# Hybrid decoder block on eight cores: value units ahead of the key units in the beats, and two moves of the next weights

## The chip, the cores and the metric

The kernel runs on the eight cores of one Trainium2 chip. Each core works by itself on its own inputs; nothing is exchanged. The metric is device time in microseconds (us) of the slowest core, and a run is as long as that core. The hardware profile records one execution; it was taken on core 0, the slowest of the eight.

## What is computed

One layer of a hybrid decoder over 2048 positions of width 1024. The normalised input is projected once and feeds three causal mixers, whose outputs are gated, merged and projected back:

```
h = rms_norm(x, norm_pre)
proj = einsum('bld,dn->bln', h, w_in)
y_a = gdn_branch(...)         # short conv, then the chunked gated delta rule over q, k, v
y_b = diff_attn_branch(...)   # two softmax maps per head, causal, ALiBi
y_c = short_conv_branch(...)
out = sum_b sigmoid(gate_b) * (y_b @ w_branch[b]);  x = x + rms_norm(out @ w_out, norm_post)
...
lower = where(strict, einsum('bhncd,bhnsd->bhncs', k_beta, k) * decay, 0.0)
unit_lower = lower + eye
sol = triangular_solve(unit_lower, rhs)      # per chunk, in gdn_branch
```

A core produces 256 of the 2048 rows (two tiles of 128). For them it needs the keys and values of all positions, so every core computes those four projections (delta keys and values, attention keys and values) in full, and everything else for its own rows alone.

## The kernel before

**Units.** The full-length projections are 16 units, each 128 output channels by 2048 positions. The list `FULL` sets their order: four `k` and four `v` (delta rule), then four `K` (attention keys) and four `V` (attention values). A unit is four blocks of 512 columns; `full_block` computes a block with 8 x 3 matmuls, because each float32 operand is split into a high and a low fp32r part (L1011: high by high, L1012: high by low, L1013: low by high). The weights of a unit, 512 KB, come with `load_wide` on SyncE's queue (SP) into one of two slots, once the unit two before is over; ScalarE (ACT) rounds the high part (`wide_high`), GpSimd (POOL) subtracts the low part (`wide_low`, a `w_r<-w_slot,w_r` row of the trace).

**Beats.** From unit 8 on (`BEAT_UNIT`) the program runs in 32 beats, one block each. Every engine's loop goes through them in the same order, and each queue is strictly in order. A K block goes through five steps: VectorE (DVE) scales it from PSUM into `raw`, ACT copies the rounded part into `stage` (`beat_block`) and stores it, POOL subtracts (`raw<-raw,stage`), ACT stores that too (`beat_low`). A V block needs VectorE's scaling into `stage` and one store.

**What rides on the beats.** In beats 2 to 17, tile c = n - 2 of the delta rule is prepared: SP loads the keys (`kT`) and a decay table (`dec`), TensorE (PE) transposes the keys and forms the Gram product (L1104, L1017), ACT makes `ktok` and the decays, POOL adds a mask to `dec`, VectorE multiplies (`chunk_low`, `dec<-bank,dec`), and SP stores `low_all`. For each tile SP's queue holds in this order: kT, dec, ktok store, low store; `dec` has four buffers, so its load waits until the low store of four tiles earlier has landed.

**The inversions.** The 32x32 diagonal blocks of `lower` are inverted by VectorE in two batches of eight tiles, row by row, in place of the solve (`inverse_rows`, a long run of small multiplies and reductions on `inv_prod` and `inv_Tt`). `INV_FROM` and `INV_BEATS` say from which beat on and over how many beats the rows are spread; after `take_block(n)` VectorE does the group of rows of beat n. Batch 0 runs from beat 13 over 6 beats, batch 1 from 20 over 8. `load_blocks(b)` (L711) brings a batch in, once batch b-1 has been inverted; ACT makes the transpose (`invert_turn`), `store_inverse(b)` stores both (L716, L719). Batch 1 begins (a memset, L1978) only when both stores of batch 0 have landed.

**The end of the beats.** `xo_hi` and `xo_lo` are the own rows' inputs. `xo_hi` lies over `raw`, so ACT writes it once all K stores have landed. VectorE writes `xo_lo` (L2029) in beat 31 once the stores of both inversions have landed (`dve.wait_ge(C["inv_st"], 64)`), since it lies over `inv_prod`. TensorE's own blocks begin when both are written; the delta rule's chunks, attention and the merge follow.

## Time and profile before

| | us |
|---|---|
| median of two runs | 876.37 (874.7 to 878.05) |
| the profiled execution | 876.1 |
| its span on core 0 | 874.3 |
| spans of the eight cores | 859.5 to 874.3 |
| TensorE busy | 813.8 (93%) |
| VectorE busy | 503.5 (58%) |
| GpSimd busy | 363.8 (42%) |
| ScalarE busy | 345.2 (39%) |

The span is from the first to the last instruction. Busy time is that of the engine's own instructions; issuing a DMA, waiting and semaphores are not counted. Time stamps below are us from the start of the span. The beats lie between about 213 and 427.

### The profile page before, as it was taken

The page shows a single profiled execution, that of the slowest core. Times are in us where ns is not written, and L with a number is a line of the kernel's source. Part 1 is how long each engine was busy: PE and PEld are TensorE (multiplying, and loading weights), DVE is VectorE, ACT ScalarE, POOL GpSimd, SP SyncE. Part 2 cuts the span into 40 slices and gives each one's busy share as a digit, 9 for nine tenths or more (in the row PEclk, how much of TensorE's full clock was granted, in tenths as well). Part 3 has the DMA queues.
Part 4 walks back from the last instruction along what each step waited for, and adds up shares of the span by engine and source line. Part 5 has one row for each costly group of instructions (what it writes and reads, how often), then busy time and mean ns, then how long its engine had stood idle before and what let it go on. Part 6 is the DMA issues. An engine that isn't in the chain of part 4 may idle for free.

```text
span 874.3 us, 13456 instructions; the slowest of 8 cores (859.5 to 874.3 us)
## 1 busy us (share of the span) xinstructions
PE 813.8 (93%) x5077; PEld 707.7 (81%) x5077; DVE 503.5 (58%) x910; ACT 345.2 (39%) x671; POOL 363.8 (42%) x221
## 2 busy tenths in 40 slices
PE   4999999999999979989997999999997889999997
PEld 3577888888887867878886999999996778989985
DVE  4892958655321279589552236444831666574894
ACT  5762212110564643401131342433432456556662
POOL 3781110111343432111464656655752575554620
PEclk9999999999999989999998999999999799999999
DMA  7521222124889979651686767767759948744881
GB/s 173 191 98 48 96 97 73 72 74 106 137 233 232 242 189 229 151 145 66 163 223 183 183 191 199 195 169 187 217 134 237 269 137 236 176 127 170 263 285 49
DMA packets 113904, 145.17 MB, mean 166 GB/s; under 512 B 32240, under 2 KB 80560, under 8 KB 110384
## 3 DMA queue, kind: packets, MB, share of 16 engines
q1 hardware_dynamic: 105696, 123.31, 52.3%
q10 hardware_dynamic: 8144, 21.01, 7.6%
q8 instruction: 41, 0.67, 0.4%
q14 instruction: 23, 0.19, 0.1%
HBM read 107.55 MB, written 36.73 MB: 165 GB/s over the span
## 4 chain that ended last, share of the span: by engine, by line
PE 63%; DMA 18%; DVE 7%; SPq 5%; ACT 2%; issue 2%; POOL 2%; DVEq 0%; ACTq 0%; POOLq 0%
PE bank L1011 15%; PE bank L1013 15%; PE bank L1012 15%; DMA low_all<-dec 10%; PE bank L1017 8%; DMA w_slot<-w_own 4%; DVE s_buf L1815 3%; DVE xT_lo L1815 2%; DMA stage<-x_pieces 2%; SPq L711 1%; PE bank L1286 1%; PE bank L1051 1%; POOL w_r L891 1%; PE bank L1238 1%; PE bank L1214 1%
## 5 line engine op out<-in xcount | busy, mean ns | idle before, releaser
L891 POOL TENSOR_TENSOR w_r<-w_slot,w_r 128x1024 fp32r<-128x1024 f32 x68 | 172.4, 2536 | 229.5 <-ACT w_r L1404 226.8
L1011 PE MATMUL bank<-xT_hi,w_r 128*128 128x512 f32 x512 | 206.8, 404 | 15.9 <-DVE xT_lo L1815 11.5
L1013 PE MATMUL bank<-xT_hi,w_r 128*128 128x512 f32 x512 | 202.0, 395 | 0.0
L1012 PE MATMUL bank<-xT_lo,w_r 128*128 128x512 f32 x512 | 201.8, 394 | 0.0
L1011 PE MATMUL bank<-xo_hi,w_r 128*128 128x256 f32 (+1 forms) x448 | 132.6, 296 | 11.1 <-POOL w_r L891 10.4
L1404 ACT ACTIVATE w_r<-w_slot 128x1024 fp32r<-128x1024 f32 (+1 forms) x74 | 74.7, 1029 | 170.6 <-DMA w_slot<-w_full 80.4
L1011 PEld LDWEIGHTS bank<-xT_hi,w_r 128*128 128x128 f32 x512 | 97.8, 191 | 40.3 <-DVE xT_lo L1815 14.2
L1012 PE MATMUL bank<-xo_lo,w_r 128*128 128x256 f32 (+1 forms) x448 | 127.4, 284 | 0.0
L1013 PE MATMUL bank<-xo_hi,w_r 128*128 128x256 f32 (+1 forms) x448 | 127.2, 284 | 0.0
L1013 PEld LDWEIGHTS bank<-xT_hi,w_r 128*128 128x128 f32 x512 | 97.7, 191 | 21.1
L1012 PEld LDWEIGHTS bank<-xT_lo,w_r 128*128 128x128 f32 x512 | 97.9, 191 | 20.6 <-issue 1.0
L1011 PEld LDWEIGHTS bank<-xo_hi,w_r 128*128 128x128 f32 x448 | 85.5, 191 | 13.9 <-POOL w_r L891 11.3
L1012 PEld LDWEIGHTS bank<-xo_lo,w_r 128*128 128x128 f32 x448 | 85.6, 191 | 0.8 <-issue 0.5
L1013 PEld LDWEIGHTS bank<-xo_hi,w_r 128*128 128x128 f32 x448 | 85.6, 191 | 0.0
L1815 DVE SCALAR_TENSOR_TENSOR stage<-raw,vec,stage 128x2048 f32<-128x2048 f32 x24 | 66.7, 2778 | 0.9
L891 POOL TENSOR_TENSOR pairM<-low,consts 128x512 f32<-128x512 f32 x16 | 20.6, 1286 | 73.1 <-DMA ktok<-ktok_all 73.1
L891 POOL TENSOR_TENSOR raw<-raw,stage 128x512 fp32r<-128x512 f32 x16 | 17.5, 1096 | 79.3 <-ACT stage L1404 79.3
L1812 DVE TENSOR_TENSOR inv_prod<-inv_Tt,inv_L 128x2 f32<-128x2 f32 (+45 forms) x122 | 45.3, 411 | 8.1 <-DMA inv_L<-low_all 8.1
L1815 DVE SCALAR_TENSOR_TENSOR xT_lo<-stage,vec,xT_hi 128x512 fp32r<-128x512 f32 x32 | 43.9, 1428 | 5.8 <-ACT xT_hi L1404 5.8
L1812 DVE TENSOR_TENSOR state<-state_d,bank 128x512 f32<-128x512 f32 x14 | 9.6, 688 | 63.1 <-PE bank L1017 63.1
L1404 ACT ACTIVATE v_new<-bank 128x512 f32<-128x512 f32 x15 | 9.0, 597 | 80.5 <-PE bank L1017 80.5
L1812 DVE TENSOR_TENSOR raw<-bank,rs_pre 128x512 f32<-128x512 f32 x36 | 23.8, 685 | 28.0 <-PE bank L1013 26.5
(229 smaller groups left out, 1462.5 us busy)
## 6 DMA issues: line engine op xcount, KB each, us to landing
w_slot<-w_own SPq DMA_DIRECT2D x56, 512.0 KB, 5.0
kv_saved<-stage ACTq DMA_DIRECT2D x8, 1024.0 KB, 3.9
k_in<-k_parts SPq DMA_DIRECT2D x8, 1024.0 KB, 12.4
w_slot<-w_full SPq DMA_DIRECT2D x14, 512.0 KB, 4.8
stage<-x_pieces SPq DMA_DIRECT2D x6, 1024.0 KB, 5.5
wb_raw<-w_branch SPq DMA_DIRECT2D x24, 256.0 KB, 4.9
kT<-kv_saved SPq DMA_DIRECT2D x16, 256.0 KB, 6.8
dec<-cum_rows SPq DMA_DIRECT2D x16, 256.0 KB, 6.1
```

The costliest lines, as they stand in the source:

```text
L711: sp.dma_start(inv_L[s * n:(s + 1) * n, :, :], low_all[BATCH * b:BATCH * (b + 1), :, at, at].rearrange("c h i j -> (c h) i j")).then_inc(C ...
L891: return pool.tensor_tensor(out_, a, b, op)
L1011: pe.matmul(dst, lhs[0], rhs[0], start=first, stop=False)
L1012: pe.matmul(dst, lhs[0], rhs[1], start=False, stop=False)
L1013: return pe.matmul(dst, lhs[1], rhs[0], start=False, stop=last)
L1017: last = pe.matmul(dst[:, h * P:(h + 1) * P], lhs[:, h, :], rhs[:, h, :], start=True, stop=True)
L1051: last = pe.matmul(bank[AB_BANK + rb][0:4 * H, :], w_ab[:, k, :], x[:, k, rb * R:(rb + 1) * R], start=start, stop=stop)
L1214: last = pe.matmul(bank[1][0:HALF, h * HALF:(h + 1) * HALF], low[p][HALF:P, h, 0:HALF], Tt64[p][HALF:P, h, HALF:P], start=True, stop=True)
L1238: last = pe.matmul(bank[2][0:HALF, h * HALF:(h + 1) * HALF], T11[:, h, :], Z2[:, h, :], start=True, stop=True)
L1404: return act.activation(out_, in_, func, **kw)
L1812: return dve.tensor_tensor(out_, a, b, op)
L1815: return dve.scalar_tensor_tensor(out_, a, s, b, op0, op1)
```

## The change

- `FULL` now runs k, v, three V, four K, the last V. `BEAT_UNIT` is the first V. K blocks are beats 12 to 27 (before: 0 to 15), V blocks are 0 to 11 and 28 to 31; all waits counted in K blocks follow.
- Batch 0 of the inversion is spread over 7 beats (13 to 19), batch 1 over 8 from beat 21.
- In beat 19 SP issues the weights of unit 14 and then `load_blocks(1)`; `store_inverse(0)` has moved to beat 20, where it stands behind both of these and behind two loads of own weights.
- POOL's `wide_low` stands ahead of the K part of its beat.
- ACT's copies for `xo_hi` moved from beat 18 to beat 30.

```diff
 FULL = ([("k", h, BW + h * P) for h in range(H)] + [("v", h, 2 * BW + h * P) for h in range(H)]
-        + [("K", h, COL_ATT + BW + h * P) for h in range(H)] + [("V", h, COL_ATT + 2 * BW + h * P) for h in range(H)])
+        + [("V", h, COL_ATT + 2 * BW + h * P) for h in range(H - 1)] + [("K", h, COL_ATT + BW + h * P) for h in range(H)]
+        + [("V", H - 1, COL_ATT + 2 * BW + (H - 1) * P)])
...
-BEAT_UNIT = [kind for kind, _, _ in FULL].index("K")
+BEAT_UNIT = [kind for kind, _, _ in FULL].index("V")
 BEATS = [(u, rb) for u in range(BEAT_UNIT, len(FULL)) for rb in range(RB)]
+K_BEATS = [n for n, (u, _) in enumerate(BEATS) if FULL[u][0] == "K"]
...
-INV_FROM, INV_BEATS = (13, 20), (6, 8)
-
+INV_FROM, INV_BEATS = (13, 21), (7, 8)
+
+WIDE_EARLY = TILES + GRAM_FROM + 1
+assert (WIDE_EARLY + 1) % RB == 0
...
             for n, (u, rb) in enumerate(BEATS):
-                if rb == 0 and u + 1 < len(FULL):
+                if rb == 0 and u + 1 < len(FULL) and n != WIDE_EARLY + 1:
                     load_wide(WIDE.index(u + 1))
...
                 if n == INV_FROM[0] + INV_BEATS[0]:
                     store_inverse(0)
-                if c - 2 == TILES - 1:
+                if n == WIDE_EARLY:
+                    load_wide(WIDE.index(u + 2))
                     load_blocks(1)
...
-                if n < K_BEATS:
-
-                    part, high = raw[0][:, GDN_CONV - 1:][:, rb * R:(rb + 1) * R], stage[0][:, rb * R:(rb + 1) * R]
-                    pool.wait_ge(staged, len(CONVS) + n + 1)
-                    tt(part.bitcast(F32R), part, high, ALU.subtract).then_inc(k_low, 1)
                 if rb == 1 and u + 1 < len(FULL):
                     wide_low(WIDE.index(u + 1))
+                if n in K_BEATS:
+
+                    part, high = raw[0][:, GDN_CONV - 1:][:, rb * R:(rb + 1) * R], stage[0][:, rb * R:(rb + 1) * R]
+                    pool.wait_ge(staged, len(CONVS) + K_BEATS.index(n) + 1)
+                    tt(part.bitcast(F32R), part, high, ALU.subtract).then_inc(k_low, 1)
...
-                if n == K_BEATS + 2:
-
-                    for m in range(K_BEATS - RB, K_BEATS):
+                if n == K_BEATS[-1] + 3:
+
+                    for m in K_BEATS[-RB:]:
                         act.wait_ge(*block_stored(m))
```

SP's queue from the last low store on, before. `w_slot_75` and `w_slot_76` hold full units' weights, here of units 14 and 15; `w_slot_79`, `w_slot_80` own ones.

```order
L702 DMA low_all<-dec_108 128x4x128
L716 DMA diag<-inv_Tt 32x4x1024
L719 DMA diag<-inv_prod 32x4x1024
L711 DMA inv_L<-low_all 32x32x32 x4
L605 DMA w_slot_75<-w_full 128x1024
L657 DMA w_slot_79<-w_own 128x1024
L657 DMA w_slot_80<-w_own 128x1024
L605 DMA w_slot_76<-w_full 128x1024
L716 DMA diag<-inv_Tt 32x4x1024
L719 DMA diag<-inv_prod 32x4x1024
```

The same stretch of SP's queue in the changed kernel (its line numbers are two higher):

```order
L704 DMA low_all<-dec_108 128x4x128
L607 DMA w_slot_75<-w_full 128x1024
L713 DMA inv_L<-low_all 32x32x32 x4
L659 DMA w_slot_79<-w_own 128x1024
L659 DMA w_slot_80<-w_own 128x1024
L718 DMA diag<-inv_Tt 32x4x1024
L721 DMA diag<-inv_prod 32x4x1024
L607 DMA w_slot_76<-w_full 128x1024
L718 DMA diag<-inv_Tt 32x4x1024
L721 DMA diag<-inv_prod 32x4x1024
```

The weights of unit 14 moved from behind the second batch's blocks to the front; the store of the first inverse moved from the front to behind the blocks and two own weight loads.

POOL's queue before, from the weights of unit 13 in beat 17 to its last two own subtractions; behind beat 17 it holds no K part.

```order
L891 TENSOR_TENSOR w_r_85<-w_slot_75,w_r_87 128x1024
L891 TENSOR_TENSOR dec_103<-dec_103,consts 128x512
L891 TENSOR_TENSOR raw_92<-raw_92,stage_96 128x512
L891 TENSOR_TENSOR dec_104<-dec_104,consts 128x512
L891 TENSOR_TENSOR raw_92<-raw_92,stage_96 128x512
L891 TENSOR_TENSOR dec_107<-dec_107,consts 128x512
L891 TENSOR_TENSOR dec_108<-dec_108,consts 128x512
L891 TENSOR_TENSOR w_r_86<-w_slot_76,w_r_88 128x1024
L891 TENSOR_TENSOR w_r_85<-w_slot_75,w_r_87 128x1024
L891 TENSOR_TENSOR w_r_86<-w_slot_76,w_r_88 128x1024
L891 TENSOR_TENSOR w_r_89<-w_slot_79,w_r_91 128x1024
L891 TENSOR_TENSOR w_r_90<-w_slot_80,w_r_87 128x1024
```

POOL's queue in the changed kernel from beat 16 on, to the same own subtractions:

```order
L894 TENSOR_TENSOR dec_107<-dec_107,consts 128x512
L894 TENSOR_TENSOR raw_92<-raw_92,stage_96 128x512
L894 TENSOR_TENSOR dec_108<-dec_108,consts 128x512
L894 TENSOR_TENSOR w_r_86<-w_slot_76,w_r_88 128x1024
L894 TENSOR_TENSOR raw_92<-raw_92,stage_96 128x512 x4
L894 TENSOR_TENSOR w_r_85<-w_slot_75,w_r_87 128x1024
L894 TENSOR_TENSOR raw_92<-raw_92,stage_96 128x512 x4
L894 TENSOR_TENSOR w_r_86<-w_slot_76,w_r_88 128x1024
L894 TENSOR_TENSOR raw_92<-raw_92,stage_96 128x512 x3
L894 TENSOR_TENSOR w_r_89<-w_slot_79,w_r_91 128x1024
L894 TENSOR_TENSOR w_r_90<-w_slot_80,w_r_87 128x1024
```

The K parts (`raw<-raw,stage`) now stand in beats 12 to 27, eleven of them behind the unit weights of beat 17, and each unit's weights ahead of the K part of their beat.

## Rows read from the trace of the kernel before

**Rows 1.** Engine waits of TensorE, 215 to 500 us: total, times, longest

```profile
PE bank L1104 <- DMA kT<-kv_saved: 4.1, 3, 1.8
PE bank L1011 <- POOL w_r L891: 3.8, 3, 2.5
PE bank L1017 <- DVE dec L1812: 3.6, 3, 2.3
```

**Rows 2.** TensorE in order of time: start, us, instruction [idle before, releaser]

```profile
229.70 0.60 PE L1104 MATMUL bank<-consts,kT 128*128 128x128 f32 x4
...
236.50 0.60 PE L1104 MATMUL bank<-consts,kT 128*128 128x128 f32 x4
...
349.37 0.39 PE L1011 MATMUL bank<-xT_hi,w_r 128*128 128x512 f32 x1
...
354.81 0.39 PE L1011 MATMUL bank<-xT_hi,w_r 128*128 128x512 f32 x1
...
427.24 0.28 PE L1011 MATMUL bank<-xo_hi,w_r 128*128 128x264 f32 x1
```

**Rows 3.** A stretch: length; PE, PEld, DVE, ACT, POOL busy; PEclk, DMA share, GB/s

```profile
321.40:330.80 9.40, 8.97 (x39) 7.21 (x38) 9.40 (x28) 4.18 (x17) 5.33 (x4) 0.79 0.76 229
```

**Rows 4.** VectorE in order of time, core 0

```profile
371.18 0.91 DVE L1978 MEMSET inv_Tt<- 128x1024 f32 x1 [7.32 <-DMA diag<-inv_prod]
...
375.70 0.16 DVE L1812 TENSOR_TENSOR inv_prod<-inv_Tt,inv_L 128x1 f32<-128x1 f32 x1 [3.43 <-DMA inv_L<-low_all]
...
389.55 0.68 DVE L1812 TENSOR_TENSOR stage<-bank,rs_last 128x512 f32<-128x512 f32 x1
...
422.61 2.38 DVE L2029 CAST xo_lo<-xT_lo 128x1056 fp32r<-128x1056 f32 x2
```

**Rows 5.** Stretches of the inversions (columns as in 3): core 0 twice, core 5

```profile
313.47:360.80 47.33, 41.47 (x192) 33.85 (x191) 45.07 (x142) 24.00 (x89) 13.92 (x9) 0.93 0.72 181
375.70:413.10 37.40, 34.87 (x147) 28.37 (x146) 37.33 (x129) 2.12 (x2) 5.25 (x2) 0.95 0.29 101
...
309.48:355.30 45.82, 37.96 (x177) 31.20 (x176) 45.75 (x142) 24.20 (x89) 13.84 (x9) 0.93 0.66 189
```

**Rows 6.** SP's queue, core 0: start and length of each issue

```profile
363.05 0.53 SPq L719 DMA_DIRECT2D diag<-inv_prod  x1
364.62 7.11 SPq L711 DMA_DIRECT2D inv_L<-low_all  x4
...
373.51 0.91 SPq L657 DMA_DIRECT2D w_slot<-w_own  x2
```

**Rows 7.** Other cores: core 6 DVE; core 5 SP, DVE; core 3 SP

```profile
308.92 0.16 DVE L1812 TENSOR_TENSOR inv_prod<-inv_Tt,inv_L 128x1 f32<-128x1 f32 x1 [4.57 <-DMA inv_L<-low_all]
...
357.56 0.53 SPq L719 DMA_DIRECT2D diag<-inv_prod  x1
362.61 0.91 DVE L1978 MEMSET inv_Tt<- 128x1024 f32 x1 [2.24 <-DMA diag<-inv_prod]
...
359.88 4.92 SPq L711 DMA_DIRECT2D inv_L<-low_all  x4
```

**Rows 8.** GpSimd, then VectorE beside it and without it, core 0

```profile
320.78 2.38 POOL L891 TENSOR_TENSOR w_r<-w_slot,w_r 128x1024 fp32r<-128x1024 f32 x1
...
320.15 3.10 DVE L1812 TENSOR_TENSOR inv_prod<-inv_Tt,inv_L 128x91 f32<-128x91 f32 x2
...
383.36 0.40 DVE L1812 TENSOR_TENSOR inv_prod<-inv_Tt,inv_L 128x91 f32<-128x91 f32 x2
...
326.22 1.09 POOL L891 TENSOR_TENSOR raw<-raw,stage 128x512 fp32r<-128x512 f32 x1 [1.83 <-ACT stage L1404]
```

**Rows 9.** TensorE after a later wait: instruction, then its stretch (columns as in 3)

```profile
474.05 2.05 PE L1017 MATMUL bank<-Ts,pairM 128*128 128x128 f32 x8 [6.21 <-DMA Ts<-diag]
...
473.80:476.00 2.20, 1.95 (x9) 1.98 (x10) 0.00 (x0) 0.00 (x0) 2.20 (x2) 0.50 0.92 314
476.00:480.00 4.00, 4.00 (x25) 4.00 (x24) 1.99 (x6) 0.60 (x1) 3.86 (x4) 0.63 0.04 12
```

More of the change, by code:

```diff
@@ L535, in build @@
         KEYS_U = [u for u, (kind, _, _) in enumerate(FULL) if kind == "k"]
-        KS = [u for u, (kind, _, _) in enumerate(FULL) if kind == "K"]
-        K_BEATS = RB * len(KS)
         def stage_free(e, u):
@@ L1512, in beat_block @@
                     f(stage[0][:, cols].bitcast(F32R), raw[0][:, GDN_CONV - 1:][:, cols], ACT.Copy).then_inc(staged, 1)
-                    act.wait_ge(staged, len(CONVS) + n + 1)
+                    act.wait_ge(staged, len(CONVS) + K_BEATS.index(n) + 1)
                     act.dma_start(k_parts[0, h, :, cols], stage[0][:, cols]).then_inc(store_by[n % RB][0], 16)
@@ L1520, in beat_low @@
                 cols = slice(rb * R, (rb + 1) * R)
-                act.wait_ge(k_low, n + 1)
+                act.wait_ge(k_low, K_BEATS.index(n) + 1)
                 act.dma_start(k_parts[1, FULL[u][1], :, cols], raw[0][:, GDN_CONV - 1:][:, cols]).then_inc(store_by[n % RB][0], 16)
@@ L1589, in _ @@
                 beat_block(n)
-                if 0 <= n - 1 < K_BEATS:
+                if n - 1 in K_BEATS:
                     beat_low(n - 1)
-                if n == K_BEATS + 2:
-                    for m in range(K_BEATS - RB, K_BEATS):
+                if n == K_BEATS[-1] + 3:
+                    for m in K_BEATS[-RB:]:
                         act.wait_ge(*block_stored(m))
@@ L1853, in take_block @@
                         dve.wait_ge(conv_done, CONVS.index(before_in_slot(u)) + 1)
-                    if kind == "K" and u > BEAT_UNIT:
+                    if kind == "K":
                         block_free(dve, BEATS.index((u, rb)))
```

## The prediction, made before the changed kernel was run

> **What bounds the kernel now.** TensorE is busy for 93% of the span, so I read its waits first. Between 215 and 500 us they are small and scattered over three releasers: key loads, weights from POOL and VectorE's `chunk_low` [rows 1]. The change works on these. Next I asked how long the beats would take without any wait. A beat with a Gram product takes 6.80 us (229.70 to 236.50) and a plain one 5.44 us (349.37 to 354.81) [rows 2]. From the transposes of beat 2 at 229.70, fifteen more Gram beats, some 1.25 us for the last transposes and Gram product, and fourteen plain beats make 229.70 + 102.0 + 1.25 + 76.2 = 409.1. The own blocks begin at 427.24 [rows 2], so 18.1 us are lost. About 12 of them are the waits of rows 1 and one on ScalarE; much of the rest is a lower clock behind them: from 321.4 to 330.8 the granted clock is 0.79 [rows 3], which alone is 9.4 x 0.21 = 2.0 us.
>
> Then I asked what else has to be over at 427.24, and read VectorE's timeline. It is full while it inverts: 45.07 busy of 47.33 us and 37.33 of 37.40 on core 0, 45.75 of 45.82 on core 5 [rows 5]. The whole is one chain. Batch 0 runs from 313.47 to A = 360.80; its store goes through SP and lands, and the memset of batch 1 starts at 371.18; its first product is at 375.70, when its blocks have landed; it ends at 413.10; transpose and store follow, and `xo_lo` runs from 422.61 to 424.99 [rows 4, 5]. That is 2.2 us before the own blocks begin. So TensorE ends last now, but the chain behind it has almost no slack. A shorter beat phase is worth 2.2 us and no more unless the chain is shorter too. The sum has to be made for the chain.
>
> **The change, part by part, along that chain.**
>
> *Start of batch 0.* Its blocks can be loaded when the low store of tile 7 has landed. With V units in beats 0 to 11 a beat issues one 256 KB store in place of two, ScalarE and POOL lose their K parts, and SP's queue (one low store's landing per tile) should keep up with TensorE. The bound below: without waits beat 13's block ends at 229.70 + 11 x 6.80 = 304.5; scaling and memsets bring VectorE to about 306.2. The bound above is core 0's own 313.47 [rows 5]. The best core of now starts at 308.92 [rows 7]. It is the slowest core that counts, so I take 309.5, 4.0 us earlier.
>
> *Batch 0.* VectorE is saturated, so what is added is paid. Core 5's 45.82 us [rows 5] hold no wait to speak of; core 0's 47.33 hold 2.26 of them, which go when the queue is never empty. Added: one more beat of scaling, `chunk_low` and logs, 0.68 + 0.69 less overlaps, 1.35 us. Added too: K parts on POOL now run through all of it, six where now about three do, 3 x 1.09 [rows 8] = 3.3 us of POOL. The price of POOL beside VectorE: a pair of products over 91 elements takes 3.10 us beside the 2.38 us weight part and 0.40 for one pair without [rows 8], so 2.7 us for that one; over the whole of batch 0, 45.07 us of VectorE's time stand against the 37.33 of batch 1 for the same products, with 13.92 and 5.25 us of POOL beside them [rows 5]. Taking off the scalings and `chunk_low` (about 6.8 and 4.2 us) leaves 38.3 and 33.1: 5.2 us for 8.7 us of POOL, 0.6 per us at most. I take 0.54, so 1.7 us. Batch 0 lasts 45.8 + 1.35 + 1.7 = 48.9, and A = 309.5 + 48.9 = 358.4 (now 360.8).
>
> The Trainium skill, SBUF, section "Who interferes with whom", has the port pair between GpSimd and a VectorE operation with two SBUF inputs as an exclusive lock: the second one fully blocks until the first is over. By that rule POOL's added 3.3 us would cost 3.3 us, not 1.7, and the same again in batch 1; the rows agree for the weight part (2.7 for 2.38) and show less over a whole batch, where half the operations are reductions.
>
> *From A to the first product of batch 1.* Now 14.9 us, of which the store takes the first 10.4. In the change SP does not store first. The low store of tile 15 has been landed, so `load_blocks(1)` starts at A + 0.2. It holds SP for 7.11 us on core 0 and 4.92 on core 3 [rows 6, 7]; I take 6.0. Two own weight loads take 0.91 [rows 6], the store of `inv_Tt` 0.65, and the store of `inv_prod` goes at A + 8.0 (ScalarE's transpose, done at A + 2.2, is hidden). Now it lands 8.1 us after its issue on core 0 (363.05 to 371.18) and 5.1 on core 5 (357.56 to 362.61) [rows 4, 6, 7]. With 1 MB of own weights issued just ahead, as much as the two stores hold, it can take as long as now at best (5.1) and 8.1 + 5.1 = 13.2 at worst; I take 8.5, nearer to now's, since part of the load goes beside it. Memsets add 1.0. The first product is at A + 17.5 = 375.9 (from A + 13.0, with 4.92 and 5.1, to A + 23, with 7.11 and 13.2). The blocks, which end the wait now, are long there. So the two moves cost this chain about 2.6 us.
>
> *Batch 1.* 37.4 us now. Seven scalings as before. Six K parts (22 to 27) and one weight part run beside it, 6 x 1.09 + 2.38 = 8.9 us of POOL against 5.25 now (two weight parts, the second an own one that comes later in the change): + 3.7 x 0.54 = 2.0. It ends at 375.9 + 39.4 = 415.3 (now 413.1).
>
> *End.* Transpose, store and `xo_lo` take 11.9 us as now (413.10 to 424.99), so the own blocks start at 427.2. ScalarE's `xo_hi` in beat 30 lies beside the store's landing and costs nothing: transpose 2.2, own weights 2.1, copies 2.6 make 415.3 + 7.5. If the store landed at once it would be last, by some 2 us.
>
> *TensorE.* The 2.5 us wait for unit 14's weights [rows 1] goes. The next thing late are unit 15's. ScalarE rounds them in beat 25, behind beat 24's scaling, which VectorE gives behind three groups of rows: 14.5 us after the first product, as 389.55 + 0.68 stands to 375.70 now [rows 4], with POOL about 391.4. Copies of ScalarE and POOL's 2.38 follow, beat 28 starts at about 395.7, and four plain beats end at 417.5, with a lower clock 419. The K part that `wide_low` was moved past would have added 1.09. TensorE is 8 us ahead of the chain, so every stall it loses in the beats is paid back in one wait at the own blocks.
>
> *Behind the wait.* TensorE comes out of such a wait slow: after 6.21 us idle its granted clock was 0.50 for 2.2 us and 0.63 over the next 4.0 [rows 9], a loss of 1.1 + 1.5 = 2.6 us. The next own weights (third and fourth) are loaded in time then, which gives back about 0.5.
>
> Sum on core 0: 427.2 - 427.24 = 0.0 at the start of the own blocks, + 2.6 - 0.5 behind it, **2.1 us more**: 876.1 + 2.1 = 878.2. The profiled execution is 0.3 us under the median of 876.37, which changes nothing. I say 878.0.
>
> **The rivals.**
>
> *The chain shortens.* For it: the DMA traffic of beats 0 to 11 falls, and the start of batch 0 hangs on landings; the own weight loads may hardly delay the store. With every term at its lower bound: start 306.2, batch 0 of 47.2 with no price for POOL, 13.0 to batch 1, 37.4 and 11.9 to the end make 415.7, 11.5 us earlier, and TensorE, done at 411 to 413, does not stop it: 876.1 - 11.5 + 2.1 = 867. Half of that gives 872. Against it: every K part that leaves the first beats comes back under an inversion.
>
> *Without the chain*, if only TensorE's waits counted, the own blocks would begin at 409.1 to 411: 16 to 18 us less, 859. Against it: VectorE's 84.7 us of inversions stand in the trace and none is taken out. This is the only way to faster by 2%.
>
> *Slower: the store of the first inverse.* Its place is behind the blocks and 1 MB of weights. With an issue of 7.1 us for the blocks and a landing of 13.2 the gap is A + 23, and all of it is added: + 5.5, 883.7. It decides from a landing of about 6.4 us (8.5 less the 2.1 of the sum): above it the change is slower than before, given the other terms. If POOL's added 7.0 us cost VectorE one for one, as its weight part does [rows 8], and not at 0.54, that is 3.3 us more: 881.5 by itself, 887 with the late store. To be 2% slower it would need a landing of some 24 us, which nothing here shows.
>
> *The change does nothing for TensorE*: the waits of rows 1 stay, as the two that come from VectorE's first groups may. The chain hides it; the time is the forecast's.
>
> **How the numbers follow.** Forecast (874 to 882): 0.5. The chain shortens (866 to 874): 0.26. Slower by the store and the port (882 to 890): 0.21. TensorE alone: 0.02. The range from 867 to 886 leaves out a tenth on each side. A measurement of this kernel can tell about 2%, 17.5 us, from no change: faster than 859 only in the third case, slower than 894 only outside all bounds. So faster 0.02, same 0.95, slower 0.03.
>
> **What would show it.** In the changed profile: few waits for `kT<-kv_saved` before 300 us; the first product of batch 0 between 307 and 311 and its length near 49 us; `store_inverse(0)` some 8 us behind A, and 17.5 us from A to batch 1's first product; batch 1 near 39.4 us; one wait of TensorE of 5 to 10 us before the first own block, put down to `xo_lo` or a `diag` store, and a clock near 0.5 behind it. I am wrong if the own blocks start before 422, or if TensorE does not wait there.

## The result and the profile after

| | before | after |
|---|---|---|
| median, us | 877.96 (10 runs) | 889.24 (11 runs) |
| ratio after / before | | 1.013 (1.0094 to 1.0166) |
| profiled execution | 876.1 | 891.54 |
| its span, core 0 | 874.3 | 889.7 |
| spans of the eight cores | 859.5 to 874.3 | 877.7 to 889.7 |
| own blocks start, core 0 | 427.24 | 437.38 |

The kernel became 1.3% slower; 878.0 with 867 to 886 was forecast. It is more than the scatter and less than the 2% that the chances were about. The medians above are of one comparison; three later ones, on three chips, had medians of 874.2 to 876.4 for the kernel before, so each later ratio is to its own executions of before. In some executions of most kernels the four cores of one die, or of both, run at a lower clock and the time is longer: medians include these, ratios don't, and two of the four times over six beats are such, so it has no ratio.

TensorE was busy for 817.9 us, 4.1 more than before, in a span 15.4 us longer (the page of the changed kernel, its span and its busy times):

```profile
span 889.7 us, 13453 instructions; the slowest of 8 cores (877.7 to 889.7 us)
...
PE 817.9 (92%) x5077; PEld 713.3 (80%) x5077; DVE 495.0 (56%) x910; ACT 346.5 (39%) x671; POOL 367.3 (41%) x221
```

Engine waits of TensorE from 215 to 500 us, core 0, as [rows 1]:

```profile
PE bank L1014 <- DVE xo_lo L2032: 6.9, 1, 6.9
PE bank L1107 <- DMA kT<-kv_saved: 5.1, 2, 2.6
PE bank L1014 <- POOL w_r L894: 5.0, 2, 4.3
PE bank L1020 <- DVE dec L1815: 4.5, 4, 1.9
```

The wait for `xo_lo` is new. The three kinds that the change worked on [rows 1] are all still there, none of them shorter. In order of time, TensorE at beat 28 and at its first own block, as [rows 2]:

```profile
407.00 0.80 PE L1014 MATMUL bank<-xT_hi,w_r 128*128 128x512 f32 x1 [4.25 <-POOL w_r L894]
437.38 0.59 PE L1014 MATMUL bank<-xo_hi,w_r 128*128 128x264 f32 x1 [6.86 <-DVE xo_lo L2032]
```

TensorE is 6.9 us early at the own blocks, and VectorE's chain decides when they start. Here is that chain, VectorE in order of time, core 0, as [rows 4]:

```profile
312.47 0.16 DVE L1815 TENSOR_TENSOR inv_prod<-inv_Tt,inv_L 128x1 f32<-128x1 f32 x1 [4.41 <-DMA inv_L<-low_all]
...
386.61 0.91 DVE L1981 MEMSET inv_Tt<- 128x1024 f32 x1 [15.78 <-DMA diag<-inv_prod]
387.81 0.16 DVE L1815 TENSOR_TENSOR inv_prod<-inv_Tt,inv_L 128x1 f32<-128x1 f32 x1
...
435.99 1.33 DVE L2032 CAST xo_lo<-xT_lo 128x1056 fp32r<-128x1056 f32 x2 [7.35 <-DMA diag<-inv_prod]
```

Stretches of the changed kernel on core 0 (columns as in [rows 3]): batch 0, the gap to batch 1, batch 1, TensorE's wait, and the 3 and then 4 us behind it.

```profile
312.47:365.30 52.83, 43.82 (x198) 35.72 (x197) 45.68 (x144) 23.91 (x89) 18.95 (x13) 0.94 0.76 190
365.30:387.81 22.51, 22.51 (x101) 18.66 (x100) 2.41 (x5) 4.35 (x4) 4.54 (x3) 1.00 0.92 198
387.81:427.10 39.29, 35.04 (x148) 28.55 (x148) 39.22 (x129) 4.86 (x7) 9.35 (x7) 0.96 0.29 94
430.40:437.38 6.98, 0.12 (x2) 0.01 (x1) 1.39 (x3) 3.19 (x5) 4.67 (x2) 0.76 0.94 298
437.38:440.40 3.02, 3.02 (x14) 3.02 (x14) 1.85 (x3) 1.06 (x1) 2.36 (x3) 0.50 0.31 110
440.40:444.40 4.00, 4.00 (x33) 4.00 (x33) 2.57 (x5) 1.06 (x1) 1.05 (x1) 0.94 0.31 67
```

Two things are to be seen against [rows 5]. Batch 0 lasts 52.83 us with VectorE busy for only 45.68 of them: it waits 7 us, where it had waited 2.3. And the gap to batch 1, 14.9 us before, is 22.5, with the DMA engines busy at 0.92 throughout. What VectorE waits for in batch 0:

```profile
DVE dec L1815 <- ACT dec L1407: 3.3, 3, 1.1
DVE log_coef L1818 <- ACT tab_lnss L1407: 2.3, 2, 1.5
DVE raw L1815 <- PE bank L1016: 1.5, 1, 1.5
```

These are inputs of a beat (its scaling, logs and `chunk_low`), not inputs of the inversion. SP's queue in the gap, as [rows 6], and behind it the DMA view of the same 22.5 us (count, KB each, median us from issue to landing):

```profile
365.47 5.11 SPq L713 DMA_DIRECT2D inv_L<-low_all  x4
370.62 2.64 SPq L659 DMA_DIRECT2D w_slot<-w_own  x2
373.31 0.96 SPq L718 DMA_DIRECT2D diag<-inv_Tt  x1
374.31 0.73 SPq L721 DMA_DIRECT2D diag<-inv_prod  x1
```

```profile
w_slot<-w_own SPq DMA_DIRECT2D x2, 512.0 KB, 11.6
inv_L<-low_all SPq DMA_DIRECT2D x4, 128.0 KB, 7.0
k_parts<-stage ACTq DMA_DIRECT2D x2, 256.0 KB, 7.2
k_parts<-raw ACTq DMA_DIRECT2D x2, 256.0 KB, 9.9
diag<-inv_Tt SPq DMA_DIRECT2D x1, 512.0 KB, 11.7
diag<-inv_prod SPq DMA_DIRECT2D x1, 512.0 KB, 12.0
```

The store leaves 9.0 us behind the end of batch 0 (365.3) and takes 12.0 to land. Beside it stand four key stores on ScalarE's queue, which the prediction had not thought of.

One core's milestones scatter by some us. So every kernel is compared by means over the eight cores of its profiled execution, read from the same rows as above on each core. Batch 0 and batch 1 run from their first product to their last reduction; gap is what lies between; landing is from the issue of `diag<-inv_prod` to the memset; own is the start of the first own block; wait is TensorE's idle time ahead of it; idle is batch 0 less VectorE's busy time in it. Lengths compare well across the rows, the starts (own) less so: the eight cores of the kernel before average 868.2 us in the profiled execution of the first row, and 866.8, 864.7 (six beats, no key part, store first with no key stores, weights first) and 868.6 us (the last two rows, "and GpSimd's order", "store late, no key stores") in the later comparisons, so up to 4 us between starts can lie in the chip.

```
                               batch 0  idle   gap  landing  batch 1   own    wait  ratio
before                           45.7    0.5  13.4    5.9     37.6   422.3   0.0
after                            51.2    4.3  23.2   13.6     39.3   434.8   6.6   1.013
store first                      50.6    3.3  17.3    7.3     39.4   426.9   8.0   1.0084
own weights behind the store     51.0    3.9  19.5   12.3     39.3   429.7   7.7   1.0111
before, store late               45.6    0.3  20.9    8.5     35.6   424.4   0.3   1.0010
order of units alone             46.7    0.5  18.1    6.8     41.6   429.4   0.0   1.0149
... and GpSimd's order           46.9    1.1  17.8    6.5     41.3   428.3   1.4   1.0083
store first, six beats           46.9    1.6  21.3   10.9     39.1   426.9   1.4   -
no key part on GpSimd            49.3    4.4  22.4   13.5     36.3   425.0   6.0   1.0072
store first, no key stores       50.0    2.8  10.9    4.7     39.8   430.3   0.4   -
store late, no key stores        49.6    2.1  15.2    7.7     39.1   435.2   5.5   -
before, weights first            45.1    0.3  16.7    8.4     35.7   419.4   0.0   1.0007
before, seven beats              49.2    2.0  12.1    5.4     38.5   425.1   0.0   1.0012
after, GpSimd's order undone     50.9    2.5  23.4   13.4     39.4   435.1   0.2   1.0133
```

### The profile page after: what moved, and what is told of

The parts are those of the page before. It is cut to its first block, busy times and chain, and to the rows that moved or that the text cites. A ratio compares the mean times of both kernels' runs of the same rounds, so it can differ in the third digit from the quotient of the medians.

```text
span 889.7 us, 13453 instructions; the slowest of 8 cores (877.7 to 889.7 us)
## 1 busy us (share of the span) xinstructions
PE 817.9 (92%) x5077; PEld 713.3 (80%) x5077; DVE 495.0 (56%) x910; ACT 346.5 (39%) x671; POOL 367.3 (41%) x221
## 4 chain that ended last, share of the span: by engine, by line
PE 36%; DVE 6%; DMA 4%; issue 2%; ACT 1%; SPq 1%; POOL 1%; DVEq 0%; ACTq 0%; POOLq 0%
PE bank L1020 8%; PE bank L1014 7%; PE bank L1015 6%; PE bank L1016 6%; DMA w_slot<-w_own 3%; DVE s_buf L1818 3%; PE bank L1289 2%; PE bank L1266 1%; PE bank L1304 1%; DVE gated L1815 1%; PE bank L1241 1%; PE bank L1217 1%; DMA v_in<-v_saved 1%; PE bank L1172 1%; PE bank L1278 1%
## 5 line engine op out<-in xcount | busy, mean ns | idle before, releaser
L894 POOL TENSOR_TENSOR w_r<-w_slot,w_r 128x1024 fp32r<-128x1024 f32 x68 | 175.1, 2575 | 220.9 <-ACT w_r L1407 218.0
L1014 PE MATMUL bank<-xo_hi,w_r 128*128 128x256 f32 (+1 forms) x448 | 134.5, 300 | 16.8 <-POOL w_r L894 9.9
L1015 PE MATMUL bank<-xo_lo,w_r 128*128 128x256 f32 (+1 forms) x448 | 129.3, 289 | 0.0
L1016 PE MATMUL bank<-xo_hi,w_r 128*128 128x256 f32 (+1 forms) x448 | 129.0, 288 | 0.0
L1014 PEld LDWEIGHTS bank<-xo_hi,w_r 128*128 128x128 f32 x448 | 87.9, 196 | 19.6 <-POOL w_r L894 10.8
L1015 PEld LDWEIGHTS bank<-xo_lo,w_r 128*128 128x128 f32 x448 | 87.5, 195 | 0.8 <-issue 0.5
L1016 PEld LDWEIGHTS bank<-xo_hi,w_r 128*128 128x128 f32 x448 | 87.5, 195 | 0.0
L1818 DVE SCALAR_TENSOR_TENSOR stage<-raw,vec,stage 128x2048 f32<-128x2048 f32 x24 | 68.7, 2861 | 0.9
L894 POOL TENSOR_TENSOR dec<-dec,consts 128x512 f32<-128x512 f32 x16 | 23.2, 1450 | 56.6 <-DMA dec<-cum_rows 56.6
L1818 DVE SCALAR_TENSOR_TENSOR xT_lo<-stage,vec,xT_hi 128x512 fp32r<-128x512 f32 x32 | 37.2, 1216 | 6.2 <-ACT xT_hi L1407 6.2
```

What stands on the lines that cost most here:

```text
L894: return pool.tensor_tensor(out_, a, b, op)
L1014: pe.matmul(dst, lhs[0], rhs[0], start=first, stop=False)
L1015: pe.matmul(dst, lhs[0], rhs[1], start=False, stop=False)
L1016: return pe.matmul(dst, lhs[1], rhs[0], start=False, stop=last)
L1818: return dve.scalar_tensor_tensor(out_, a, s, b, op0, op1)
```

## The experiments

The theory: the chain batch 0, store, batch 1, store, `xo_lo` sets the start of the own blocks, and what made it longer is the late store (S), the seventh beat (L) and the key stores that now run beside batch 0 and the gap (D, formed after the first four runs). Rivals: TensorE's own waits for weights (W), and GpSimd beside VectorE.

**The store first.** The changed kernel, with the store ahead of the blocks again.

```diff
-                if n == INV_FROM[0] + INV_BEATS[0]:
-                    store_inverse(0)
                 if n == WIDE_EARLY:
                     load_wide(WIDE.index(u + 2))
+                    store_inverse(0)
                     load_blocks(1)
```

> The changed kernel with one thing put back: SP stores the first inverse as soon as it is there, ahead of the second batch's blocks and of the own weight loads (unit 14's weights stay in front). Theory S (the late store is the main cost: over the eight cores the gap from the end of batch 0 to the first product of batch 1 grew from 13.4 to 23.3 us): the gap falls back to about 14 us, the own blocks start 9 us earlier, near 426 in place of 434.8, and the time is 880 us, within 1% of the kernel before. Theory L (the inversion itself became longer, by seven beats and the K parts beside it): the gap shortens but the time stays at 886 or more.

Measured 884.99 us, ratio 1.0084 (1.0042 to 1.0127); the changed kernel has 1.013 (1.0094 to 1.0166). The gap falls by 5.9 us, to 17.3 and not to the 14 expected, and the own blocks start 7.8 us earlier. The mean span of the eight cores, over the executions that the ratios use, falls from 881.0 to 873.6 us; the time of the slowest core falls less, by 4 us of the 11, and the intervals of the two ratios overlap. VectorE's rows on core 0:

```profile
370.29 0.91 DVE L1980 MEMSET inv_Tt<- 128x1024 f32 x1 [5.00 <-DMA diag<-inv_prod]
...
377.85 0.16 DVE L1814 TENSOR_TENSOR inv_prod<-inv_Tt,inv_L 128x1 f32<-128x1 f32 x1 [6.46 <-DMA inv_L<-low_all]
```

By these milestones the late store is the largest single part. But now the blocks end the wait, and the gap is still 3.9 us longer than before: something else slows them.

**The own weights behind the store.** The two own weight loads follow the store in beat 20; it still goes behind the blocks.

```diff
-                if c == TILES + 2:
-                    load_own(0)
-                    load_own(1)
                 if n == INV_FROM[0] + INV_BEATS[0]:
                     store_inverse(0)
+                if c == TILES + 2:
+                    load_own(0)
+                    load_own(1)
```

> The changed kernel with the two loads of own weights (1 MB) moved behind the store of the first inverse; the second batch's blocks stay in front. If the megabyte is what delays the store's landing (12 to 16 us in the changed kernel, 5 to 8 before): landing 6 to 8 us, gap near 15 us, time 881. If the blocks, with 4096 pieces of 128 bytes, are what it queues behind: landing stays above 11 us, gap 20 or more, time 886 or more.

Measured 886.01 us, ratio 1.0111 (1.0022 to 1.0199). The gap falls from 23.2 to 19.5 us, most of it issue time: on core 0 the store now leaves at 364.04 right behind the blocks' 4.60 us. The landing only falls from 13.6 to 12.3. So the 1 MB of own weights ahead of it is at most a small part of what makes the landing long.

**The kernel before with the store just as late.** Ahead of it stand the blocks, the weights of unit 14 and the own weights.

```diff
-                if n == INV_FROM[0] + INV_BEATS[0]:
+                if n == INV_FROM[0] + INV_BEATS[0] + 1:
                     store_inverse(0)
```

(The store goes in beat 20; `load_blocks(1)` has been issued in beat 19.)

> The kernel before with the one move alone: the store of the first inverse in beat 20, behind the second batch's blocks, unit 14's weights and the two own loads. Theory S: the gap grows from 13.4 to 23 us or more (1.5 MB of weights stand in front here), the chain passes TensorE by some 7 us and costs it clock: 886 to 890. Theory L: within 3 us of the kernel before, 881 at most.

Measured 876.42 us, ratio 1.001 (0.9974 to 1.0045). The gap grows by 7.4 us, the own blocks start only 2.2 us later, and the time does not move, where theory S had expected 886 to 890. Two readings follow. Landing takes 8.5 us here and 13.6 in the changed kernel, though more weights stand ahead of it here; it also leaves 2.8 us later behind the end of batch 0 (11.2 and 8.4). And the chain of the kernel before has more slack than the 2.2 us between `xo_lo` and the own blocks: batch 1 is 2.0 us shorter when it starts later, and the tail to `xo_lo` 1.6 us shorter (9.4 in place of 11.0), since `xo_lo` in the kernel before had not waited for the store. It followed a block's scaling, which had waited for TensorE (VectorE of the kernel before, core 0, just ahead of the last row of [rows 4]):

```profile
422.00 0.69 DVE L1812 TENSOR_TENSOR stage<-bank,rs_pre 128x512 f32<-128x512 f32 x1 [4.75 <-PE bank L1013]
```

So in the kernel before `xo_lo` kept step with TensorE's last beats, and the chain behind it had been ready earlier.

**The order of the units alone.** The value units go ahead; SP's order, GpSimd's order and `INV_FROM` are as before. The edit is against the changed kernel; its lines on GpSimd and on unit 14's weights are left out here.

```diff
-INV_FROM, INV_BEATS = (13, 21), (7, 8)
+INV_FROM, INV_BEATS = (13, 20), (6, 8)
...
-                if n == WIDE_EARLY:
-                    load_wide(WIDE.index(u + 2))
+                if c - 2 == TILES - 1:
                     load_blocks(1)
```

> The order of the units alone (three V, four K, one V), with the inversions over 6 and 8 beats from 13 and 20, SP's and GpSimd's order as before. Theory S: batch 0 starts 1 to 2 us earlier, GpSimd's K parts beside both inversions cost some 3 us, the gap is 13 to 14 us: 878, between 874 and 883. Theory L: 884 or more, as the K parts stand under the inversions here too.

Measured 893.17 us (5 runs), ratio 1.0149 (1.0049 to 1.0249), where theory S had expected 878 with a gap of 13 to 14 us. Batch 0 lasts 46.7 us, so key parts on GpSimd add only 1.0 us to it. The gap is 18.1 us with the store in front, as in the run with the store first: it comes with the order of the units. TensorE waits 8.2 us a core between 350 and 450 us for weights of GpSimd, which stand behind a key part. GpSimd on core 0:

```profile
383.43 1.09 POOL L893 TENSOR_TENSOR raw<-raw,stage 128x512 fp32r<-128x512 f32 x1 [17.38 <-ACT stage L1406]
384.48 2.34 POOL L893 TENSOR_TENSOR w_r<-w_slot,w_r 128x1024 fp32r<-128x1024 f32 x1
```

**The same with GpSimd's order of the change.**

```diff
+                if rb == 1 and u + 1 < len(FULL):
+                    wide_low(WIDE.index(u + 1))
                 if n in K_BEATS:
...
-                if rb == 1 and u + 1 < len(FULL):
-                    wide_low(WIDE.index(u + 1))
```

> The order of units with GpSimd's weight part ahead of its key part (all of the rest, the store, the weights of unit 14 and the beats of the inversion, as in the kernel before). Against the run with the order of units alone, whose TensorE waited 8.2 us a core for weights behind a key part. Theory W: these waits fall to 2 to 5 us, the beats end 3 to 4 us earlier and the chain ends last, own blocks at 425 to 427 in place of 429.4, time 879 to 884. Rival (the weight part waits for something else): own blocks at 429, time as with the order of units alone.

Measured 884.16 us, ratio 1.0083 (1.0052 to 1.0115). TensorE's wait for these weights falls from 8.2 to 4.2 us a core, but the own blocks start only 1.0 us earlier. On core 0 the weight part now waits itself, for ScalarE's rounding, and that for the weights' landing (GpSimd, then ScalarE):

```profile
383.37 2.34 POOL L893 TENSOR_TENSOR w_r<-w_slot,w_r 128x1024 fp32r<-128x1024 f32 x1 [14.55 <-ACT w_r L1406]
```

```profile
382.23 1.06 ACT L1406 ACTIVATE w_r<-w_slot 128x1024 fp32r<-128x1024 f32 x1 [14.59 <-DMA w_slot<-w_full]
```

These are unit 14's weights, which SP sends behind the second batch's blocks, as before. With the order of units alone the same queue shows why they are late: the blocks take 9.66 us to issue (7.11 before [rows 6]), and the weights leave at 373.69. So W is real where the weights stay behind the blocks, and on core 0 it follows from the slow blocks. In the changed kernel, which loads these weights earlier, TensorE's one long wait for weights on core 0 is for unit 15's, at 407.00.

**All of the change, store first, batch 0 over six beats.**

```diff
-INV_FROM, INV_BEATS = (13, 21), (7, 8)
+INV_FROM, INV_BEATS = (13, 20), (6, 8)
```

> The changed kernel with the store of the first inverse back in front (as in the run with the store first) and, besides, batch 0 of the inversion over six beats again. Measured so far, as means over the eight cores: batch 0 lasts 45.7 us before, 51.2 in the changed kernel, 50.6 with the store first; with the order of units alone, over six beats, 46.7. Theory L (seven beats pace batch 0, it is not VectorE's work that makes it longer): batch 0 falls to 46 to 47.5 us, the own blocks start some 3 to 4 us earlier than with the store first (423 to 424 against 426.9), and the time is 3 us less: 880 to 882, or 1.003 to 1.006 of the kernel before. Rival (GpSimd's K parts beside VectorE make it longer): batch 0 stays at 50 us and the time at 885.

879.04 and 882.78 us, on their mean 0.9% above the 872.7 that the executions of before behind the ratios average here. The times are the expected 880 to 882, but before is faster in this comparison, and the 0.3 to 0.6% expected did not come. Batch 0 falls from 50.6 to 46.9 us, as L has it. The expected earlier start of the own blocks did not come: they start at 426.9 as with seven beats. The gap took all of it back, 21.3 in place of 17.3, with a landing of 10.9 in place of 7.3. On core 0 the weights of unit 14 leave at 352.05 and the store right behind them at 353.29, where with seven beats 6.8 us lie between (356.05 and 362.84); that this is what made the landing long was not tested. And `xo_lo` now follows TensorE's last beats (a wait of 1.4 us, a tail of 12.7 in place of 10.1), so the two chains end together.

**The kernel before over seven beats.**

```diff
-INV_FROM, INV_BEATS = (13, 20), (6, 8)
+INV_FROM, INV_BEATS = (13, 21), (7, 8)
...
-                if n == INV_FROM[0] + INV_BEATS[0]:
+                if n == INV_FROM[0] + INV_BEATS[0] - 1:
                     store_inverse(0)
```

> The kernel before with batch 0 of the inversion over seven beats and batch 1 from beat 21, the store of the first inverse still ahead of the second batch's blocks. No unit and no other queue is moved. Theory L (a seventh beat makes batch 0 longer because each beat's products wait for that beat's block): batch 0 grows from 45.7 to 49 to 51 us; TensorE's waits for chunk_low of 4.8 us shrink to some 3; the own blocks start 1 to 3 us later than before, and the time is 875 to 878, ratio 1.001 to 1.004. Rival (the prediction's term: one more beat of scaling and chunk_low, 1.35 us): batch 0 lasts 47.1 and the time does not move.

Measured 878.01 us, ratio 1.0012 (0.9982 to 1.0041). Batch 0 grows by 3.5 us with no key part added: 2.0 us more of busy time and 1.5 us more of idle time. Core 0's stretch:

```profile
317.11:367.86 50.75, 45.38 (x204) 37.43 (x203) 48.35 (x144) 24.18 (x89) 13.13 (x9) 0.90 0.62 179
```

L is shown on the old kernel. It costs no time there that the ratio could tell: the gap is 1.3 us shorter, and the slack takes part of the rest. The own blocks start 2.9 us later in this profile, but its cores average 871.8 us and those of the nine executions behind the ratio 868.6, as do those of before.

**No key part on GpSimd.** GpSimd's subtraction for the low part of the keys is left out.

```diff
-                    part, high = raw[0][:, GDN_CONV - 1:][:, rb * R:(rb + 1) * R], stage[0][:, rb * R:(rb + 1) * R]
                     pool.wait_ge(staged, len(CONVS) + K_BEATS.index(n) + 1)
-                    tt(part.bitcast(F32R), part, high, ALU.subtract).then_inc(k_low, 1)
+                    pool.sem_inc(k_low, 1)
```

> The changed kernel without GpSimd's subtraction for the low part of the keys (the unsubtracted stage is stored as it stands; that part of the result is left out), everything else as in the changed kernel. It prices GpSimd beside VectorE. The prediction took 0.54 us of VectorE per us of GpSimd: by that batch 1, with six K parts of 1.09 us, falls from 39.3 to 35.7 us, batch 0 (paced by seven beats) by 1 to 3.5 us from 51.2. Rival 1 (an exclusive lock, one for one): batch 1 falls by 6.5 us to 32.8. Rival 2 (no price): both stay. The gap between the batches stays at 23 us. Time: with 0.54, 884 to 887; with no price 889.

Measured 880.29 us, ratio 1.0072 (1.0047 to 1.0098); 884 to 887 was expected, from the changed kernel's 889, but the kernel before is 3.8 us faster in this comparison than in the first (medians of 874.2 and 877.96). Core 0:

```profile
304.25:352.42 48.17, 45.12 (x216) 37.63 (x215) 46.30 (x144) 23.33 (x88) 9.84 (x6) 0.96 0.79 204
...
374.49:410.84 36.35, 33.95 (x150) 27.80 (x149) 36.28 (x129) 4.85 (x7) 2.36 (x1) 1.00 0.29 101
```

Batch 1 is 2.9 us shorter for 7.0 us less of GpSimd (both as means of the cores): 0.42 us of VectorE per us of GpSimd. In batch 0 VectorE's busy time falls by 1.9 us for 8.3 us: 0.24. Neither "one for one", which would have taken 7.0 us off batch 1, nor "no price" stands. The Trainium skill, SBUF — State Buffer, section "Who interferes with whom", says that a VectorE instruction with two SBUF inputs contends with a GpSimd instruction that reads SBUF, and that a reduction (`tensor_reduce`) does not. Half of VectorE's instructions in the inversions are such reductions, so a price between the two agrees with it. Batch 0 also starts 4 us earlier, at 306.6; the six beats, of the same comparison, start at 306.5, so that need not be the edit.

**No key stores around the gap, store first, and store late.** In beats 18 to 22 neither part of the keys is stored; both runs send those ten stores early instead, in beats 1 to 10, with other data.

```diff
-                    act.dma_start(k_parts[0, h, :, cols], stage[0][:, cols]).then_inc(store_by[n % RB][0], 16)
+                    if 18 <= n <= 22:
+                        act.sem_inc(store_by[n % RB][0], 16)
+                    else:
+                        act.dma_start(k_parts[0, h, :, cols], stage[0][:, cols]).then_inc(store_by[n % RB][0], 16)
```

> The changed kernel with the store of the first inverse first, and without the stores of the key parts of beats 18 to 22 (ten stores of 256 KB; those places are filled with other data in the first beats instead, so this part of the result is not the reference's). It asks why batch 1 starts late even with the store first: its gap is 17.3 us from the end of batch 0 to the first product of batch 1, against 13.4 before, with 7.8 us of waiting for the blocks. Theory D (the key stores, which now run through beats 18 to 22, hold up the landing of the blocks' small pieces): the gap falls to 13 to 14.5 us, and the issue of the blocks on core 0 from 9.5 us to 5 to 7. Rival (the weights of unit 14 ahead of the blocks, or the issue itself): the gap stays at 16 to 17.5 us.

> The changed kernel (store of the first inverse late, in its place) without the stores of the key parts of beats 18 to 22, as in the run before it with the store first (those places are filled with other data in the first beats, so this part of the result is not the reference's). In the changed kernel the late store lands in 13.6 us (mean of the cores), in the kernel before with the store moved just as late in 8.5. Theory D (the key stores are what made the landing long, not the own weights ahead of it): it lands in 7 to 9.5 us and the gap between the batches falls from 23.2 to 16.5 to 19. Rival (the own weights or something else of the change): landing stays at 12 to 14 us, gap above 21.

With the store first the gap falls from 17.3 to 10.9 us, below what was expected; with the store late from 23.2 to 15.2, and its landing from 13.6 to 7.7. Core 0 of the first (VectorE, then SP) and of the second (SP, then its DMA view):

```profile
377.41 0.91 DVE L1991 MEMSET inv_Tt<- 128x1024 f32 x1 [1.98 <-DMA diag<-inv_prod]
...
382.23 0.16 DVE L1825 TENSOR_TENSOR inv_prod<-inv_Tt,inv_L 128x1 f32<-128x1 f32 x1 [3.72 <-DMA inv_L<-low_all]
```

```profile
374.21 4.54 SPq L713 DMA_DIRECT2D inv_L<-low_all  x4
```

```profile
378.92 0.59 SPq L721 DMA_DIRECT2D diag<-inv_prod  x1
...
diag<-inv_Tt SPq DMA_DIRECT2D x1, 512.0 KB, 7.1
diag<-inv_prod SPq DMA_DIRECT2D x1, 512.0 KB, 7.7
```

The issue of the blocks takes 4.5 us with the store first, where with the key stores (the run with the store first) it took twice that:

```profile
363.48 9.45 SPq L713 DMA_DIRECT2D inv_L<-low_all  x4
```

D is shown: the key stores on ScalarE's queue lengthened both the landing of the inverse and the blocks on SP's queue. What they take of the DMA engines can be read from 366 to 380 us on core 0 (queue, packets, MB, share of the 16 engines' time; q10 is ScalarE's queue, q1 SP's), first in the kernel before, then in the changed one:

```profile
q10 hardware_dynamic: 144, 0.26, 7.8%
...
q10 hardware_dynamic: 619, 1.13, 49.0%
q1 hardware_dynamic: 4194, 0.66, 46.1%
```

This agrees with the Trainium skill, DMA: Bandwidth & Descriptors, section "Issuing engines are not separate DMA queues": transfers issued by different engines run on the same DMA engines and interleave. Part of the 6 to 8 us is more than the change's own share, though. The kernel before had one value store per beat here, and these runs have none, which is the likely reason why a gap of 10.9 is below the 13.4 of before. Batch 0 starts at 319 to 321 in both, 10 us late, most likely by the ten early stores, which no run separates; the times of these two (892.3 and 893.86, one each) carry that and say nothing about the change.

**The weights of unit 14 first, in the kernel before.** A try at a kernel faster than both.

```diff
-                if rb == 0 and u + 1 < len(FULL):
+                if rb == 0 and u + 1 < len(FULL) and n != 20:
                     load_wide(WIDE.index(u + 1))
...
+                if n == 19:
+                    load_wide(WIDE.index(u + 2))
                 if n == INV_FROM[0] + INV_BEATS[0]:
                     store_inverse(0)
```

> The kernel before with one edit: the weights of unit 14 are issued in beat 19, ahead of the store of the first inverse, in place of beat 20 behind the second batch's blocks. TensorE's wait of 2.5 us on core 0 for these weights should go. The store is late by one issue (about 0.5 us) and by what 512 KB of weights ahead of it cost its landing (0 to 3 us). Theory C (the chain of the inversions ends 2 to 4 us ahead of TensorE in the kernel before): the own blocks start where the chain ends, 0 to 2 us earlier, and the time is 874 to 877, ratio 0.998 to 1.001. Rival (TensorE alone counts): 2.5 us less, 873.5 at most, ratio 0.997.

Measured 872.27 us against 874.2, ratio 1.0007 (0.9977 to 1.0036): the same. TensorE's wait for weights hardly changes (1.4 to 1.2 us a core from 350 to 450 us), the store lands 2.5 us later, and the slack takes it. That the own blocks start 2.8 us earlier in its one profile is not borne out by the times.

**The changed kernel with GpSimd's order undone.**

```diff
-                if rb == 1 and u + 1 < len(FULL):
-                    wide_low(WIDE.index(u + 1))
                 if n in K_BEATS:
...
+                if rb == 1 and u + 1 < len(FULL):
+                    wide_low(WIDE.index(u + 1))
```

> The changed kernel with GpSimd's order undone: the key part ahead of the weight part again. In the changed kernel TensorE is 6.6 us ahead of the chain of inversions at the own blocks, so a stall of 1 to 7 us in the beats should be hidden: the chain's milestones (batch 0 of 51 us, gap of 23, batch 1 of 39) stay, TensorE's wait for xo_lo shrinks, and the time is 885 to 889, no more than 2 us from the changed kernel's. Rival (the order matters by itself): 3 us or more longer.

Measured 889.32 us, ratio 1.0133 (1.009 to 1.0175): the changed kernel's, to 0.1%. TensorE's longest wait moves from the own blocks into beat 28; core 0:

```profile
406.93 0.80 PE L1014 MATMUL bank<-xT_hi,w_r 128*128 128x512 f32 x1 [12.68 <-POOL w_r L894]
```

A stall of 12.7 us in place of 4.3, and the own blocks start at 435.1 in place of 434.8 (means). So TensorE's stalls in the beats are hidden behind the chain in the changed kernel. The wait ahead of the own blocks has shrunk from 6.6 to 0.2 us by it, so a longer stall would have shown.

## Why the prediction was wrong

The path was the right one. The chain of VectorE's inversions and the late store governs, TensorE waits 5 to 10 us before the first own block, and what it loses in the beats costs nothing. But three terms of the chain fell short, all to the same side: the gap by 5.0 us, batch 0 by 3.9 and the start by 3.0. In the first two a cause was left out, and not only a size. Core 0, us against the kernel before:

| term | forecast | measured |
|---|---|---|
| start of batch 0 | -4.0 | -1.0 |
| batch 0 | +1.6 | +5.5 |
| gap to batch 1 | +2.6 | +7.6 |
| batch 1 | +2.0 | +1.9 |
| from there to `xo_lo` | 0 | -1.7 |
| slack behind `xo_lo`, used up | -2.2 | -2.2 |
| start of the own blocks | 0.0 | +10.1 |

*From A to the first product of batch 1: the step that failed most.* "Now it lands 8.1 us after its issue ... I take 8.5", with 13.2 as the worst. It landed in 12.0 on core 0 and 13.6 on the mean. The bound counted the 1 MB of own weights ahead of the store. The term left out the key stores, two of 256 KB a beat, that the new order brings into beats 18 to 22. The prediction had moved the K units' GpSimd parts into this stretch and priced them, but not their stores. Without those stores the late store lands in 7.7 us. A second, smaller part of the miss is issue time: the two own loads took 2.64 us, not 0.91, and the store left 9.0 us behind A, not 8.0. The rival "slower: the store of the first inverse" named the place and held the result (882 to 890, at 0.21). Its deciding landing (6.4 us) was passed by far, and its gap of 23 us came: 22.5 on core 0, 23.2 on the mean. Its cause was the blocks and the 1 MB of weights, though, not the key stores, and its 883.7 us kept the forecast's start and batch 0, which fell short by 6.9 us together.

*Batch 0: 48.9 forecast, 52.8 measured (51.2 on the mean).* "VectorE is saturated, so what is added is paid" holds with six beats, not with seven. On the means the term comes apart: busy time grows by 1.6 us, less than the 3.05 forecast for the beat and for GpSimd together (though GpSimd was busy for 4.3 us more, not 3.3), and idle time by 3.8 us, where none was forecast. The rows of each beat wait for that beat's scaling and decays, so a run spread over one more beat cannot end before that beat's inputs are there. Seven beats alone in the old kernel add 3.5 us; seven back to six in the changed one, with the store first, take 3.7 off.

The rival in which the chain shortens (866 to 874) had every one of these terms at its lower bound; only the tail came in below its own.

*Start of batch 0: 4.0 us earlier forecast, 1.0 came on core 0, 1.4 on the mean.* TensorE's waits for `kT` between 205 and 300 us did not go (1.3 us a core before and after). The rival "the change does nothing for TensorE" has these waits right; why the landings are no faster with one store per beat stays open.

*Batch 1: 39.3 us for the 39.4 forecast.* Two small misses cancel: GpSimd was busy for 9.4 us beside it, not 8.9, at a price of 0.42 us per us where 0.54 was taken.

*End: within 2 us.* The tail is 10.2 and not 11.9 us, because the 11.9 held a wait for a block of TensorE's. For the same reason the slack of the old chain was larger than 2.2 us: with the gap 7.4 us longer the own blocks came 2.2 us later.

*TensorE.* Beat 28 started at 407.0, not at 395.7. That step was built on the first product of batch 1, which came 11.9 us late (387.81 for 375.9) and accounts for all of it.

*Behind the wait: 2.1 us forecast, 5.3 measured on core 0, 3.1 on the mean.* On core 0 the granted clock was 0.50, its lower level, for 3.02 us and 0.94 over the next 4.0: a loss of 1.5 + 0.2 us, less than the 2.6 taken. But two runs with a longer wait, 8.0 and 7.7 us, are as long behind the first own block (445.5 and 444.6 us) as the kernel before (445.9), and the changed kernel with no wait before its own blocks takes 445.9. So the clock falls as forecast, but no time is seen to be lost by it at the end, and what made this one execution 449.0 us there is not explained. Its cores average 883.7 us and those of the ten other executions behind the ratio 881.0, so most of it is that execution's own.

How the 12.5 us (mean) at the own blocks divide: moving the store back in front gives back 7.8 us of them. What remains with the store first, 4.7 us, is by the same means batch 0 +4.9, the gap +3.9 and batch 1 +1.7, less an earlier start (-2.7, which can lie in the chip), a shorter tail (-0.9) and the slack used up (-2.2). The parts of the seventh beat (batch 0 50.6 and 46.9 us) and of the key stores (gap 17.3 and 10.9) are shown each in its place; that they would add up is not: with six beats the gap took back what batch 0 gave. GpSimd's order is worth nothing as long as the chain ends last.

## What to carry to other kernels

When work is reordered, move all of it in the sum: a unit brings its stores as well as its arithmetic. A transfer on a wait's path has to be priced with every queue's traffic beside it, not only with what stands ahead of it in its own queue. A run of small instructions spread over beats is bound by the beats' inputs as soon as its work no longer fills them, so adding a beat can cost more than the work it adds. Before a chain's slack is read from its last row, see what that row waited for: with two waits joined, the idle time shown belongs to the later one only.

## What was not expected of the hardware

- The DMA engines can be full while little moves. From 366 to 380 us of the changed kernel, while the blocks' 4096 pieces of 128 bytes and the key stores are on their way, they are busy at 0.97 and move 129 GB/s; from 380 to 386, with only the 512 KB transfers of SP's queue left (own weights, the store, unit 15's weights), they are as full and move 380 GB/s. The small pieces are not all of it: the key stores' 1.13 MB took half of the engines' time (49.0%, above). The two stretches:

```profile
380.00:386.00 6.00, 6.00 (x28) 4.99 (x27) 0.00 (x0) 0.00 (x0) 0.00 (x0) 1.00 1.03 380
366.00:380.00 14.00, 14.00 (x64) 11.59 (x63) 0.95 (x2) 3.77 (x4) 4.54 (x3) 1.00 0.97 129
```

- The issue time of such a load isn't its own: behind the store, the four `inv_L` issues took 4.5 us on core 0 without key stores beside them and 9.5 with them; ahead of the store, in the changed kernel, 5.1 with them. SP issued nothing else meanwhile.
- GpSimd beside VectorE cost 0.42 us per us in batch 1 and 0.24 in batch 0, for the same key part.
